# Expert rows gathered as one 8 KB pair of vectors in place of two 4 KB rows, in a two-layer trunk on one Trainium2 core

### What does this kernel compute?

```python
def peer_ffn(h, w_query, sub_keys, u_tab, v_tab):      # 8 heads, 16 experts of 16,384 each
    q = (hb @ w_query).reshape(bsz, PEER_BLOCK, PEER_HEADS, 2, half)
    s = jnp.einsum("bthpd,hpnd->bthpn", q, sub_keys)
    s1, i1 = lax.top_k(s[..., 0, :], PEER_TOPK)
    s2, i2 = lax.top_k(s[..., 1, :], PEER_TOPK)
    ...                                                # 16 x 16 candidates
    top, pos = lax.top_k(cand, PEER_TOPK)
    eidx = jnp.take_along_axis(cidx, pos, axis=-1)
    gate = jax.nn.softmax(top, axis=-1)
    act = jax.nn.gelu(jnp.einsum("bthkd,btd->bthk", u_tab[eidx], hb))
    coef = gate * act
    return jnp.einsum("bthk,bthkd->btd", coef, v_tab[eidx])
```

### Which lines change?

The tables `peer_u` and `peer_v` are laid side by side on the host as one table of rows of 2048 floats. One gather brings both vectors of an expert (128 rows of 8 KB); a step has 16 gathers instead of 32. One ring of 8 buffers of 2 x 1024 floats stands for the rings of 8 and 16; a buffer comes free when TensorE has used its v half. GELU, coefficient and diagonal are made for two experts at a time. VectorE begins the selection of the next step once the last diagonal of the present step is done.

```diff
-RING_U, RING_V = 8, 16
+RING = 8
+GROUP = 2
+GROUPS = PK // GROUP
...
-    ub = [tmp(D) for _ in range(RING_U)]
-    vb = [tmp(D) for _ in range(RING_V)]
+    uv = [tmp(2, D) for _ in range(RING)]
+    ub = [b[:, 0, :] for b in uv]
+    vb = [b[:, 1, :] for b in uv]
...
             def body(c, turn, _, last):
                 lv = LoopSteps(K, dve)
+
+                def coefficients(par, q):
+                    cs = slice(q * GROUP, (q + 1) * GROUP)
+                    dve.wait_ge(K.gelu_done, turn * 2 * GROUPS + par * GROUPS + q + 1)
+                    nc.vector.scalar_tensor_tensor(coef[par][:, cs], gl[:, cs], rden, ex[par][:, cs],
+                                                   ALU.mult, ALU.mult).then_inc(K.coef_done, 1)
+
                 for par in range(2):
+                    dve.wait_ge(K.soft_done, turn * 2 + par + 1)
+                    lv.link(nc.vector.reciprocal(rden, den[par]))
+                    if par == 0:
+                        dve.wait_ge(K.v_free, turn * 2 * PK + RING)
                     for k in range(PK):
                         g = par * PK + k
 
-                        dve.wait_ge(K.u_arrived[g % RING_U], (l * (NT * PAIRS) + turn) * (16 * 2 * PK // RING_U) + 16 * (g // RING_U + 1))
-                        nc.vector.scalar_tensor_tensor(ub[g % RING_U], ub[g % RING_U], 1.0, row(h3, c),
-                                                       ALU.mult, ALU.mult, accum_out=dots[:, k:k + 1]).then_inc(K.u_free, 1)
-
-                    dve.wait_ge(K.soft_done, turn * 2 + par + 1)
-                    lv.link(nc.vector.reciprocal(rden, den[par]))
-                    dve.wait_ge(K.gelu_done, turn * 2 + par + 1)
-                    nc.vector.scalar_tensor_tensor(coef[par], gl, rden, ex[par], ALU.mult, ALU.mult).then_inc(K.coef_done, 1)
-
-                    dve.wait_ge(K.v_free, turn * 2 * PK + RING_V + par * PK)
+                        dve.wait_ge(K.uv_arrived[g % RING], (l * (NT * PAIRS) + turn) * (16 * 2 * PK // RING) + 16 * (g // RING + 1))
+                        nc.vector.scalar_tensor_tensor(ub[g % RING], ub[g % RING], 1.0, row(h3, c),
+                                                       ALU.mult, ALU.mult, accum_out=dots[:, k:k + 1]).then_inc(K.dotted, 1)
+                        if k % GROUP == 0 and k:
+                            coefficients(par, k // GROUP - 1)
+                    coefficients(par, GROUPS - 1)
+
+                    dve.wait_ge(K.diag_done, turn * 2 * PK + (par + 1) * PK)
                     dve.wait_ge(K.scored, turn * 2 + par + 2)
                     lv.link(nc.vector.tensor_copy(sc, K.ps[:, 7 - par, 0:256]))
                     select_experts(K, lv, dve, sc, S, idx[1 - par], gate[1 - par])
...
                     pool.wait_ge(K.selected, turn * 2 + par + 1)
                     for k in range(PK):
                         g = par * PK + k
-                        pool.wait_ge(K.u_free, turn * 2 * PK + g + 1)
-                        pool.sem_inc(K.tick, 1)
-                        pool.indirect_dma_start(ub[g % RING_U], None, K.dram["peer_u"],
-                                                bass.IndirectOffsetOnAxis(idx[par][:, k:k + 1], 0)
-                                                ).then_inc(K.u_arrived[g % RING_U], 16)
-                    for k in range(PK):
-                        g = par * PK + k
                         pool.wait_ge(K.v_free, turn * 2 * PK + g + 1)
                         pool.sem_inc(K.tick, 1)
-                        pool.indirect_dma_start(vb[g % RING_V], None, K.dram["peer_v"],
+                        pool.indirect_dma_start(uv[g % RING].rearrange("p a d -> p (a d)"), None, K.dram["peer_uv"],
                                                 bass.IndirectOffsetOnAxis(idx[par][:, k:k + 1], 0)
-                                                ).then_inc(K.v_arrived[g % RING_V], 16)
+                                                ).then_inc(K.uv_arrived[g % RING], 16)
...
-                    act.wait_ge(K.u_free, turn * 2 * PK + RING_U + (par + 1) * PK)
-                    nc.scalar.activation(gl, dots, ACT.Gelu_apprx_tanh).then_inc(K.gelu_done, 1)
-                    act.wait_ge(K.coef_done, step + 1)
                     for k in range(PK):
                         g = par * PK + k
-                        act.wait_ge(K.v_free, turn * 2 * PK + RING_V + g - 3)
+                        if k % GROUP == 0:
+                            cs = slice(k, k + GROUP)
+                            act.wait_ge(K.dotted, turn * 2 * PK + g + GROUP)
+                            nc.scalar.activation(gl[:, cs], dots[:, cs], ACT.Gelu_apprx_tanh).then_inc(K.gelu_done, 1)
+                            act.wait_ge(K.coef_done, turn * 2 * GROUPS + g // GROUP + 1)
+                        act.wait_ge(K.v_free, turn * 2 * PK + RING + g - 3)
                         nc.scalar.activation(diag[k % 4], ident, ACT.Copy, scale=coef[par][:, k:k + 1]).then_inc(K.diag_done, 1)
...
-                        pe.wait_ge(K.v_arrived[g % RING_V], (l * (NT * PAIRS) + turn) * (16 * 2 * PK // RING_V) + 16 * (g // RING_V + 1))
                         for n in range(2):
-                            done = nc.tensor.matmul(K.ps[:, n, :], diag[k % 4], vb[g % RING_V][:, n * 512:(n + 1) * 512],
+                            done = nc.tensor.matmul(K.ps[:, n, :], diag[k % 4], vb[g % RING][:, n * 512:(n + 1) * 512],
                                                     start=False, stop=True, skip_group_check=True)
...
-            "peer_u": a["peer_u"].reshape(L * NE, D), "peer_v": a["peer_v"].reshape(L * NE, D)}
+            "peer_uv": np.concatenate([a["peer_u"].reshape(L * NE, D), a["peer_v"].reshape(L * NE, D)], 1)}
```

More of the change, by code:

```diff
@@ L1699, in _ @@
                     nc.vector.tensor_scalar(negm[0], gate[0][:, 0:1], -1.0, None, ALU.mult).then_inc(K.selected, 1)
-                    dve.sem_inc(K.u_free, RING_U)
                 c = slice(*cs)
@@ L1796, in finish @@
             def finish(c):
-                act.wait_ge(K.v_free, c * PH * PK + RING_V + PH * PK)
+                act.wait_ge(K.v_free, c * PH * PK + RING + PH * PK)
                 nc.scalar.activation(row(x, c), K.ps[:, 0:2, :].rearrange("p b n -> p (b n)"), ACT.Copy).then_inc(K.x_written, 1)
@@ L1810, in _ @@
                 score(pe, n, n, n)
-            pe.sem_inc(K.v_free, RING_V)
+            pe.sem_inc(K.v_free, RING)
             pe.sem_inc(K.x_written, 1)
@@ L1846, in program @@
     K.w_sem, K.xw_sem, K.mem_sem, K.sk_sem, K.par_sem = (K.sem(n) for n in ("w_in_place", "xattn_w", "mem_in", "subkeys", "params"))
-    K.u_free, K.v_free, K.selected, K.soft_done, K.gelu_done = (
-        K.sem(n) for n in ("u_free", "v_free", "selected", "soft_done", "gelu_done"))
+    K.dotted, K.v_free, K.selected, K.soft_done, K.gelu_done = (
+        K.sem(n) for n in ("dotted", "v_free", "selected", "soft_done", "gelu_done"))
     K.coef_done, K.diag_done, K.x_written, K.chain, K.tick = (
@@ L1852, in program @@
     K.q_done, K.q_ready, K.qt_done, K.qt_ready, K.scored = (K.sem(n) for n in ("q_done", "q_ready", "qt_done", "qt_ready", "scored"))
-    K.u_arrived = [nc.alloc_semaphore(f"u_arrived{i}") for i in range(RING_U)]
-    K.v_arrived = [nc.alloc_semaphore(f"v_arrived{i}") for i in range(RING_V)]
+    K.uv_arrived = [nc.alloc_semaphore(f"uv_arrived{i}") for i in range(RING)]
     io = nc.alloc_semaphore("io")
```

### Where does the old version spend its time?

How to read it: one execution, slowest core, us unless ns; L and a number is a source line. 1 busy time by engine, 2 the same in 40 slices (tenths; PEclk the granted TensorE clock), 3 DMA queues, 4 the chain that set the end, 5 groups by cost and what they waited for, 6 DMA issues and landing times. The chain is left out here.

```text
span 4023.5 us, 40343 instructions
## 1 busy us (share of the span) xinstructions
PE 3170.5 (79%) x10524; PEld 1743.6 (43%) x10524; DVE 2566.6 (64%) x6022; ACT 1044.5 (26%) x2258; POOL 2011.4 (50%) x2052
## 2 busy tenths in 40 slices
PE   7988775787878787887889787758787877878787
PEld 5648453333334333333355484533343333334333
DVE  1755735677676767677527457356767677776765
ACT  2341222222222222222223413222222222222222
POOL 0000002777777777777600000037777777777775
PEclk9988887888988888888999888878888898889888
DMA  3100122999999999999821001239999999999998
GB/s 128 53 0 1 42 105 91 408 407 408 407 404 409 409 407 409 409 409 407 356 98 46 1 1 42 105 138 408 409 409 409 402 409 409 407 407 409 407 408 330
DMA packets 312005, 1138.90 MB, mean 283 GB/s; under 512 B 33520, under 2 KB 39664, under 8 KB 308720
## 3 DMA queue, kind: packets, MB, share of 16 engines
q0 software_dynamic: 294912, 1073.87, 67.2%
q1 hardware_dynamic: 17008, 63.92, 4.3%
HBM read 1135.56 MB, written 2.10 MB: 283 GB/s over the span
## 5 line engine op out<-in xcount | busy, mean ns | idle before, releaser
L1830 PE MATMUL ps<-arena 128*128 128x512 f32 x4096 | 1948.9, 631 | 594.1 <-ACT arena L1788 594.1
L1747 POOL DMA_INDIRECT arena<-in_peer_u,arena x1024 | 1030.9, 1007 | 1670.2 <-issue 977.7
L1721 DVE SCALAR_TENSOR_TENSOR arena<-arena 128x1024 f32<-128x1024 f32 x1024 | 1253.5, 1226 | 675.8 <-DMA arena<-in_peer_u,arena 630.7
L1830 PEld LDWEIGHTS ps<-arena 128*128 128x128 f32 x4096 | 815.1, 203 | 1614.9 <-issue 1573.9
L1754 POOL DMA_INDIRECT arena<-in_peer_v,arena x1024 | 980.3, 957 | 312.4 <-issue 291.4
L1788 ACT ACTIVATE arena<-arena 128x128 f32<-128x128 f32 x1024 | 391.2, 400 | 1180.6 <-PE ps L1830 1151.0
L420 PE MATMUL ps<-arena 128*128 128x512 f32 x448 | 196.8, 596 | 4.4 <-PEq L223 4.4
L1783 ACT ACTIVATE arena<-arena 128x16 f32<-128x16 f32 x64 | 13.9, 218 | 698.0 <-DVE arena L1721 698.0
L423 PE MATMUL ps<-arena 128*128 128x212 f32 (+3 forms) x768 | 165.5, 371 | 0.0
L423 PEld LDWEIGHTS ps<-arena 128*128 128x128 f32 x768 | 142.9, 190 | 21.7 <-issue 5.1
L1653 PEld LDWEIGHTS ps<-arena 128*128 128x128 f32 x1088 | 135.0, 196 | 34.2 <-issue 34.1
(11 more groups left out here) (367 smaller groups left out, 3048.5 us busy)
## 6 DMA issues: line engine op xcount, KB each, us to landing
arena<-in_w_in SPq DMA_DIRECT2D x18, 1024.0 KB, 4.7
arena<-in_peer_u,arena POOLq DMA_INDIRECT x1024, 6.6
arena<-in_peer_v,arena POOLq DMA_INDIRECT x1024, 6.7
arena<-in_w_out SPq DMA_DIRECT2D x2, 4096.0 KB, 13.4
arena<-in_peer_wq SPq DMA_DIRECT2D x2, 4096.0 KB, 13.6
arena<-in_w_in SPq DMA_DIRECT2D x4, 848.0 KB, 9.7
arena<-in_w_in SPq DMA_DIRECT2D x2, 1120.0 KB, 5.1
arena<-in_w_in SPq DMA_DIRECT2D x2, 1040.0 KB, 5.5
```

The lines of the kernel that those rows point to most:

```text
L1721: nc.vector.scalar_tensor_tensor(ub[g % RING_U], ub[g % RING_U], 1.0, row(h3, c), ALU.mult, ALU.mult, accum_out=dots[:, k:k + 1]).then_inc ...
L1747: pool.indirect_dma_start(ub[g % RING_U], None, K.dram["peer_u"], bass.IndirectOffsetOnAxis(idx[par][:, k:k + 1], 0)).then_inc(K.u_arrived ...
L1830: done = nc.tensor.matmul(K.ps[:, n, :], diag[k % 4], vb[g % RING_V][:, n * 512:(n + 1) * 512], start=False, stop=True, skip_group_check=True)
```

### How long did it take before?

| | before |
|---|---|
| device time, median of 3 | 4036.75 us (4031.79 to 4036.94) |
| span of the profiled execution | 4023.5 us |
| TensorE matmul busy | 3170.5 us (79%) |
| VectorE busy | 2566.6 us (64%) |
| GpSimd busy | 2011.4 us (50%) |
| ScalarE busy | 1044.5 us (26%) |
| software DMA queue (the gathers) | 294,912 packets, 1073.87 MB, 67.2% of 16 engines |
| 1024 u dots on VectorE | 1226 ns each |
| 1024 gathers of u, 1024 of v on GpSimd | 1007 and 957 ns each |

### What was expected?

The prediction took the expert stage to be bound by its gathers, 1073.87 MB at 407 to 409 GB/s. 4037 plus 1088 of bubble less 35 for a better rate gave 5,090 us, range 4,980 to 5,200.

### Faster or slower?

New time over old: 1.256, so slower.

The changed kernel takes 5068.41 us (median of 3, 5060.80 to 5070.98) where the kernel before takes 4036.75 us: a ratio of 1.256, 95% interval 1.254 to 1.258. The predicted time was 5,090 us.

A forecast was written before the change was run, and what follows sets the result against it.

The forecast's parts named there:

- The bubble: Expert stage, last dot's start to next step's first dot: 19.6 us against a steady 2.6, so 17 us each step.
- The faster rows: Expert-stage gathers: half as many packets may lift the rate a per cent or so, worth 20 to 50 us.
- The multiplication by 64: Expert stage: 17 us of bubble charged in each of 64 steps, 1,088 us in all.
- The way to the other side: Expert-stage gathers: 8 KB packets at today's 147 ns would make a step 38 us, total 3,840 us; faster 2%.
- TensorE's clock: TensorE running at its lower clock after each bubble would push the time up; no size given.

### Why was the prediction right, and where it was off?

**The order of the work, not the form of the gathers, makes the kernel slower.** Before, VectorE chose the next step's experts while v rows of the present step were still landing. In the changed kernel u and v come together, so the last dot waits for the last landing, and the selection stands behind that dot. GpSimd then stands without an index for 24.01 us in the step looked at (23.6 on average), and the DMA queue is empty for about 17 us in each step. A step lasts 58.16 us in place of 41.18. Two runs show the cause from both sides. The old kernel with only its selection held back until the last v row had landed took 5239.04 us against 4030.07. The changed kernel with its selection cut in eleven pieces behind the first dots, and without the wait for the last diagonal ahead of it, took 4067.30 us, which takes back 1,001 of the 1,032 us. And with the selection computed twice, 9.6 us longer, the changed kernel took 612 us more, 9.56 us a step: every microsecond of it is exposed. Long rows, short ring and work by pairs were all still there in the kernel of 4067.30 us. It stayed 107 us over the 3,960 us expected of gathers that never pause; what of that belongs to the ring, the pairs or the cut selection is open.

**The bubble: right.** The prediction counted 19.6 us from the last dot of a step to the first of the next (dot, GELU and coefficient, diagonals, 10.2 us of selection, restart of the queue). The trace shows 19.41 us in the step looked at: 3.04 to the start of the selection, 10.18 of selection, 6.19 until the first row is in use. Over 17 steps (1000 to 2000 us) it is 19.3 on average. What the prediction did not count is the second landing, which comes 3.2 to 4.4 us after the first in these steps, 3.7 on average, 1.2 us later than the 2.50 us of the others.

**The faster rows: right in direction, too small.** A per cent or so was forecast, worth 20 to 50 us. A gather of 8 KB rows lands each 2.504 us (419 GB/s) where two of 4 KB took 41.18 / 16 = 2.57 us (408 GB/s): 2.5%, 1.1 us a step, about 70 us in all. That nearly cancels the late second landing, so 17.0 us a step remained, as counted. That the length of the rows is the reason is not shown. In the kernel before GpSimd issued without a wait as well: 32 gathers of 1007 and 957 ns with 0.30 us between them are 41.1 us, the whole step. Its issuing may have set the 2.57 us as well as the DMA queue, which never emptied; no run tells them apart.

In the Trainium skill, DMA: Bandwidth & Descriptors, section "Why small descriptors are slow (HBM only)", each packet costs about 3 bus cycles beside its 32-byte beats. By that an estimate for 4 KB against 8 KB rows is 128 / 131 against 256 / 259 of the peak, a gain of 1.2%; the trace shows 2.5%, and the measurement decides. The same page of the Trainium skill, section "The descriptor swizzle", has 8 data descriptors and one for completion on each of 16 engines for a transfer of 1 MiB to 128 partitions. The trace agrees in the packets it counts: 294,912 packets over 2048 gathers before and 147,456 over 1024 after are both 144 = 16 x 9 a gather.

**The multiplication by 64: the step that was off.** The prediction charged 17 us in each of 64 steps, 1,088 us, took 35 off for the rate, and gave 5,090 us, 22 over the result. It charged the ends of the two layers like any other step, but a layer's end gives time back. In the kernel before, 31.9 us of v landings and matmuls run on after the last selection (3991.6 to 4023.5); in the changed one all rows are in before it, and only 8.6 us follow (5060.6 to 5069.2). From the last selection of the first layer to the first of the second it is 663.0 us in place of 682.0. So the sum that the traces give is 64 x 17.0 = 1,088, less 23.3 and 19.0: 1,046 us, against 1,045.7 between the spans (and 1,032 between the medians). That the forecast came within 22 us is luck in part: the late second landing, about 77 us in all, was not counted, and neither were the 42 us of the layers' ends, while the rate gave 35 us more than was taken off; the three nearly cancel.

**The way to the other side: excluded.** If an 8 KB packet had cost an engine no more than a 4 KB one, the kernel would have been faster. Before, a packet took 67.2% of 16 x 4023.5 us over 294,912 = 147 ns; after, 52.3% of 16 x 5069.2 us over 147,456 = 288 ns. Cost went with bytes.

**TensorE's clock, named as a risk: it fell and cost little.** The mean granted clock went from 0.881 to 0.841 (between the levels of 1.2 and 2.4 GHz) and a matmul of the expert stage from 631 to 639 ns. What ended VectorE's wait ahead of the selection was ScalarE's diagonal, not a matmul.

**What the fusion gives and takes besides.** It saves GpSimd 937.5 us of issuing (2011.4 to 1073.9). What that is worth by itself while the queue is full is not shown. It matters where the queue starts empty: the old kernel with its selection held back needed 44.5 us for the 32 issues of a step, more than the 41 us its rows take, and was 171 us slower than the changed kernel. It takes slack away, as 8 buffers of 8 KB stand for 24 of 4 KB: with the selection in one block ahead of the dots, where its index comes in time, the kernel still took 4569.05 us, as GpSimd waited 14.7 us for a buffer in the step looked at while VectorE was busy elsewhere. In none of the forms run was the changed kernel faster than the one before. In its best form every second step lasted 40.0 to 41.6 us, at best all of it gathers at 419 GB/s and 1.1 us under the kernel before; why the others lasted 42.9 to 47.1 us stays open. Moving VectorE's early waits and the pieces of the selection two dots later made it slower (4199.96 us): GpSimd then waited 9.1 us a step for indices in place of 4.5.

### What carries over to other kernels?

When two transfers are fused, ask what used to run between them: here the second half of the gathers was the cover for choosing the next ones, and the fused kernel lost it. The bracket of the engine that issues names such work, a selection or whatever else produces addresses; the DMA view says what it costs. As long as the queue holds rows it is free, even where GpSimd waited 4.6 to 4.9 us for an index (the short steps of 40.05 us); once the queue runs empty it costs its whole length plus the tail ahead of it and the restart (here 10.2, 3.0 and 6.2 us), less one landing of 2.5 us. To hide such work behind a short ring, this kernel did best with pieces of about one microsecond, finished while rows were still landing; the block (4569 us) and the pieces begun two dots late (4200 us against 4067) show two ways to miss.

### What did the runs show of the hardware beyond what was expected?

GpSimd needs 1.24 us from one indirect gather to the next at best (0.94 us busy and 0.30 us between), and single issues of 1.5 to 1.9 us stand among them: in the old kernel with its selection held back 32 took 44.5 us from an empty queue. After the queue has been empty, the first 8 KB row is in use 5.3 us after its issue began (1547.13 to 1552.44), and the second came 4.13 us after the first though GpSimd had issued it 1.24 us later (3.2 to 4.4 us over 17 steps); most rows behind it keep 2.50 us.
